# Beginning, conv sums' bank and last block of a hybrid recurrence and convolution block, reordered

**Profiler page.** The page is one execution under the profiler, slowest core; times in us unless marked ns, Lnnn a source line. Parts: engine busy times, 40 slices in busy tenths (PEclk is TensorE's granted clock), DMA queues, the critical chain, the costliest instruction groups (busy, mean ns, idle before and its releaser), DMA issues.

```text
span 385.6 us, 6534 instructions; the slowest of 8 cores (384.0 to 385.6 us)
## 1 busy us (share of the span) xinstructions
PE 325.1 (84%) x1884; PEld 163.9 (43%) x1884; DVE 239.1 (62%) x406; ACT 223.8 (58%) x414; POOL 40.0 (10%) x99
## 2 busy tenths in 40 slices
PE   0299361999999799999998999999998999669992
PEld 0178131454444355454443454544443445234440
DVE  3425642058996567389984674689745558466654
ACT  3529703379767644788866455787546343667421
POOL 0650201000110001000201011000000021000011
PEclk9999886599999999999999999999999999899998
DMA  7999999993023232520040523000103145200114
GB/s 129 231 173 217 208 171 173 210 183 60 3 82 82 71 96 109 164 55 3 33 130 0 139 82 132 35 1 3 54 0 111 57 163 142 77 2 2 56 54 163
DMA packets 10114, 37.20 MB, mean 96 GB/s; under 512 B 1248, under 2 KB 1376, under 8 KB 9312
## 3 DMA queue, kind: packets, MB, share of 16 engines
q1 hardware_dynamic: 6624, 24.12, 20.6%
q0 software_dynamic: 3312, 12.65, 18.9%
q10 hardware_dynamic: 144, 0.02, 0.0%
HBM read 38.94 MB, written 8.39 MB: 123 GB/s over the span
## 4 chain that ended last, share of the span: by engine, by line
PE 69%; ACT 14%; issue 7%; DVE 4%; DMA 3%; POOL 1%; ACTq 1%; SPq 0%; POOLq 0%; DVEq 0%
PE ps L293 38%; PE ps L398 14%; PE ps L318 5%; DMA on<-x 3%; ACT Rbf L605 2%; PE ps L272 2%; DVE xn L806 2%; PE ps L308 2%; ACT sa L528 1%; ACT sx L644 1%; PE tr L256 1%; ACT em L591 1%; ACT sa L537 1%; PE sx L387 1%; PE tr L330 1%
## 5 line engine op out<-in xcount | busy, mean ns | idle before, releaser
L293 PE MATMUL ps<-hT,wg 128*128 128x512 bf16 x640 | 147.3, 381 | 5.7 <-ACT sa L659 5.6
L293 PEld LDWEIGHTS ps<-hT,wg 128*128 128x128 bf16 x640 | 61.5, 98 | 76.4 <-issue 9.5
L398 PE MATMUL ps<-wout,mixT 128*128 128x512 bf16 x256 | 57.2, 379 | 0.6 <-DVE mixT L941 0.6
L293 PE MATMUL ps<-hT,wp 128*128 128x512 bf16 x224 | 57.1, 407 | 0.1
L398 PEld LDWEIGHTS ps<-wout,mixT 128*128 128x128 bf16 x256 | 24.7, 98 | 29.4 <-issue 2.2
L293 PEld LDWEIGHTS ps<-hT,wp 128*128 128x128 bf16 x224 | 22.5, 104 | 27.8 <-issue 8.5
L659 ACT ACTIVATE sa<-ps 128x512 f32<-128x512 f32 x32 | 18.7, 597 | 15.7 <-PE ps L293 11.8
L806 DVE SCALAR_TENSOR_TENSOR xn<-xa,rstd,gbc 128x1024 bf16<-128x1024 f32 x12 | 15.4, 1280 | 14.8 <-POOL rstd L1123 6.6
L560 ACT COPY ktok<-tr 128x512 bf16<-128x512 bf16 x16 | 9.3, 583 | 25.2 <-PE tr L330 24.9
L855 DVE CAST_PREDICATED scm<-cb_sb,sx 128x512 bf16<-128x512 uint16 x16 | 10.9, 686 | 19.9 <-PE sx L341 19.9
L318 PE MATMUL ps<-wp,hT 128*128 128x512 bf16 x96 | 22.7, 379 | 0.0
(11 more groups left out here) (123 smaller groups left out, 494.6 us busy)
## 6 DMA issues: line engine op xcount, KB each, us to landing
xa<-x SPq DMA_DIRECT2D x10, 512.0 KB, 5.7
on<-x SPq DMA_DIRECT2D x10, 512.0 KB, 5.1
wg<-w_g POOLq DMA_DIRECT2D x5, 1024.0 KB, 43.5
bb<-x SPq DMA_DIRECT2D x8, 512.0 KB, 4.2
out<-on SPq DMA_DIRECT2D x8, 512.0 KB, 2.7
out<-bb SPq DMA_DIRECT2D x8, 512.0 KB, 2.7
wp<-w_p POOLq DMA_DIRECT2D x12, 256.0 KB, 11.9
wout<-w_out POOLq DMA_DIRECT2D x1, 2048.0 KB, 69.2
```

What stands on the lines that cost most here:

```text
L293: ins = pe.matmul(bank[:], w, hT[j % 2][:, k, :], start=(k == 0), stop=(k == 7))
L398: ins = pe.matmul(bank[:], mixT[:, k, i * 128:(i + 1) * 128], wout[:, k, hf * 512:(hf + 1) * 512], start=(n == 0), stop=(n == 7))
```

**Starting point.**

- measured times, us: 388.53 median (386.41, 388.53, 439.28)
- profiled execution, us: 387.42
- its span, us: 385.6 (cores 384.0 to 385.6)
- mean granted TensorE clock: 0.960 to 0.969
- busy, us (share of span): TensorE: 325.1 (84%)
- VectorE: 239.1 (62%)
- ScalarE: 223.8 (58%)
- GpSimd: 40.0 (10%)
- chain that ended last: TensorE 69%, ScalarE 14%, issue 7%, VectorE 4%, DMA 3%

**Computes.**

```python
h = rmsnorm(x, norm_gain)                       # x: (2048, 1024) on each core, float32
q, f_logit, v, z_a, u, gate_b, gate_c, z_b = split(h @ w_in)   # 8 groups of 512 columns
f = lb + (1 - lb) * sigmoid(f_logit);  k = 1 - f
# 4 heads of 128, chunks of 64 rows:
S_t = diag(f_t) S_{t-1} + k_t v_t^T;   o_t = S_t^T q_t
o_a = grouped_rmsnorm(o, hgrn_norm_gain, 4) * silu(z_a)
y = gate_b * causal_depthwise_conv(gate_c * u, conv_w)         # width 3
o_b = grouped_rmsnorm(y, conv_norm_gain, 8) * silu(z_b)
out = rmsnorm(x + concat(o_a, o_b) @ w_out, final_norm_gain)
```

**Change tried.** It does these things:

- The two gain rows come as 128 ready copies of the row, loaded as they stand, where one row was broadcast over the partitions.
- GpSimd begins to issue the weights when tile 0 of x has landed, not tile 1. Tiles 1 to 3 stay on SyncE's queue; tile 1 has a semaphore of its own.
- In the first block ScalarE squares tiles 4 to 7 ahead of the copies of k, VectorE normalises them in another order among scans, k and q, and TensorE transposes tile 6 ahead of the first tokens of k.
- The sums of the conv norm go to the bank `tr` instead of the ring `sx`, in all blocks, and one of them is issued one projection earlier; in the full blocks some steps of VectorE and one square of ScalarE change places.
- In the last block the projections, products and sums are in another order on TensorE, ScalarE and VectorE, and two small Ln activations stand where their table can be loaded early.
- The last block's output norm is squared by halves of a tile, its rstd is made on ScalarE (Identity, Ln, Exp) instead of GpSimd, and the last tile is scaled and stored in halves.

```diff
--- before.py
+++ after.py
@@ -86,7 +86,8 @@
         rstd = sb("rstd", [128, NT], F32)
-        ss2 = sb("ss2", [128, NT], F32)
+        ss2 = sb("ss2", [128, NT - 4], F32)
+        ss3 = sb("ss3", [128, 8], F32)
         rstd2 = sb("rstd2", [128, NT], F32)
@@ -129,13 +130,14 @@
         d_xa = [sem(f"d_xa{i}") for i in range(NXA)]
-        d_xp = [sem(f"d_xp{i}") for i in range(6)]
+        d_xp = [sem(f"d_xp{i}") for i in range(7)]
         d_xo = [sem(f"d_xo{i}") for i in range(4)]
...
+        a_r2 = sem("a_r2")
         a_tab, a_exp, a_ssq, a_ln0, a_rstd, a_hT = (
@@ -163,9 +165,9 @@
-            if 2 <= t <= 7:
-                return d_xp[t - 2], 16
-            return d_xa[t % 2], 16 * (1 if t < 2 else t // 2 - 2)
+            if 1 <= t <= 7:
+                return d_xp[t - 1], 16
+            return d_xa[t % 2], 16 * (1 if t == 0 else t // 2 - 2 - t % 2)
@@ -222,15 +224,16 @@
                 t = 4 * j + i
-                sp.wait_ge(v_fin, t + 1)
-                sp.dma_start(out=out_d[t * 128:(t + 1) * 128, :], in_=xout[i]).then_inc(d_out[i], 16)
+                for hf, half in enumerate((slice(0, D),) if t < NT - 1 else (slice(0, 512), slice(512, D))):
+                    sp.wait_ge(v_fin, t + hf + 1)
+                    sp.dma_start(out=out_d[t * 128:(t + 1) * 128, half], in_=xout[i][:, half]).then_inc(d_out[i], 16)
             load_x(0)
-            sp.dma_start(out=gbc[:], in_=ng_d.partition_broadcast(128)).then_inc(d_gbc, 16)
+            sp.dma_start(out=gbc[:], in_=ng_d).then_inc(d_gbc, 16)
             for t in range(1, 4):
...
             sp.wait_ge(d_w[GU], 16)
-            sp.dma_start(out=fgbc[:], in_=fg_d.partition_broadcast(128)).then_inc(d_fgbc, 16)
+            sp.dma_start(out=fgbc[:], in_=fg_d).then_inc(d_fgbc, 16)
             for j in range(NB):
@@ -242,7 +245,7 @@
             for i in range(4):
-                sp.wait_ge(d_out[i], 16 * NB)
+                sp.wait_ge(d_out[i], 16 * NB + (16 if i == 3 else 0))
@@ -380,11 +383,11 @@
             def sum_c(j, c):
-                bank, prev = sx.put(("sc2", j, c))
+                bank, prev = tr.put(("sc2", j, c))
                 if prev:
...
                 pe.wait_ge(a_csq, 4 * j + c + 1)
-                pe.matmul(bank[:], avg64, csq[:], start=True, stop=True).then_inc(sx.full, 1)
+                pe.matmul(bank[:].bitcast(F32), avg64, csq[:], start=True, stop=True).then_inc(tr.full, 1)
@@ -413,12 +416,11 @@
             inproj(0, GQ, 3)
+            transposes(6)
             k_tokens(0, 0)
-            transposes(6)
-            k_tokens(0, 1)
             transposes(7)
-            k_tokens(0, 2)
-            k_tokens(0, 3)
+            for i in range(1, 4):
+                k_tokens(0, i)
             for j in range(NB - 1):
@@ -460,8 +462,8 @@
                 inproj(j, GZA, 1)
+                sum_c(j, 3)
                 inproj(j, GZA, 2)
-                sum_c(j, 3)
                 inproj(j, GZA, 3)
@@ -489,25 +491,25 @@
             sum_o(j, 0)
-            update(j, 1)
             sum_c(j, 0)
             inproj(j, GGC, 2)
+            update(j, 1)
+            inproj(j, GGB, 2)
             outputs(j, 1)
-            inproj(j, GGB, 2)
+            sum_c(j, 1)
+            inproj(j, GU, 3)
             sum_o(j, 1)
             update(j, 2)
-            sum_c(j, 1)
-            inproj(j, GU, 3)
+            inproj(j, GGC, 3)
             outputs(j, 2)
-            inproj(j, GGC, 3)
+            inproj(j, GGB, 3)
             sum_o(j, 2)
             update(j, 3)
-            inproj(j, GGB, 3)
-            outputs(j, 3)
             sum_c(j, 2)
             inproj(j, GZB, 0)
+            outputs(j, 3)
+            inproj(j, GZB, 1)
             sum_o(j, 3)
-            inproj(j, GZB, 1)
             sum_c(j, 3)
@@ -536,6 +538,28 @@
                                accum_out=ss2[:, t:t + 1]).then_inc(a_ssq2, 1)
+
+            def square_last(i, hf):
+
+                t = 4 * (NB - 1) + i
+                half = slice(hf * 512, (hf + 1) * 512)
+                act.wait_ge(v_add, 2 * t + hf + 1)
+                if i == 0 and hf == 0:
+                    act.wait_ge(v_mix, 8 * NB)
+                act.wait_ge(a_ssq2, t + i + hf)
+                act.activation(out=junk[:, half], in_=xout[i][:, half], func=AF.Square,
+                               accum_out=ss3[:, 2 * i + hf:2 * i + hf + 1]).then_inc(a_ssq2, 1)
+
+            def rstd_last(i):
+                act.wait_ge(a_ssq2, 4 * (NB - 1) + 2 * i + 2)
+                act.activation(out=ss3[:, 2 * i:2 * i + 1], in_=ss3[:, 2 * i:2 * i + 1], func=AF.Identity,
+                               scale=1.0 / D, bias=epsb[:, 0:1]).then_inc(a_r2, 1)
+                act.wait_ge(a_r2, 3 * i + 1)
+                act.activation(out=ss3[:, 2 * i + 1:2 * i + 2], in_=ss3[:, 2 * i + 1:2 * i + 2], func=AF.Ln,
+                               scale=1.0 / D, bias=ss3[:, 2 * i:2 * i + 1]).then_inc(a_r2, 1)
+                act.wait_ge(a_r2, 3 * i + 2)
+                act.activation(out=rstd2[:, NT - 4 + i:NT - 3 + i], in_=ss3[:, 2 * i + 1:2 * i + 2], func=AF.Exp,
+                               scale=-0.5).then_inc(a_r2, 1)
@@ -639,13 +663,14 @@
                 n = 4 * j + c
-                bank, full = sx.get(("sc2", j, c))
-                act.wait_ge(sx.full, full)
-                act.activation(out=bank[:], in_=bank[:], func=AF.Ln, bias=epsb[:, 0:1]).then_inc(a_cln, 1)
+                bank, full = tr.get(("sc2", j, c))
+                sums = bank[:].bitcast(F32)
+                act.wait_ge(tr.full, full)
+                act.activation(out=sums, in_=sums, func=AF.Ln, bias=epsb[:, 0:1]).then_inc(a_cln, 1)
                 act.wait_ge(a_cln, n + 1)
...
                     act.wait_ge(v_cn, n)
-                act.activation(out=rsc[:], in_=bank[:], func=AF.Exp, scale=-0.5).then_inc(a_crs, 1)
+                act.activation(out=rsc[:], in_=sums, func=AF.Exp, scale=-0.5).then_inc(a_crs, 1)
@@ -661,7 +686,7 @@
             act.activation(out=pd[:, 21:22], in_=epsb[:], func=AF.Ln).then_inc(a_tab, 1)
-            act.wait_ge(v_ini, 3)
+            act.wait_ge(v_ini, 4)
             square_x(0)
@@ -676,33 +701,31 @@
                 tanh_f(0, h)
-            log_f(0, 0)
-            log_f(0, 1)
-            log_f(0, 2)
-            log_f(0, 3)
+            for h in range(4):
+                log_f(0, h)
+            copy_v(0, 0)
+            copy_v(0, 1)
             exps(0, 0)
-            for i in range(4):
-                copy_v(0, i)
+            copy_v(0, 2)
+            copy_v(0, 3)
+            square_x(4)
             exps(0, 1)
+            square_x(5)
             exps(0, 2)
-            square_x(4)
+            copy_hT(4)
             exps(0, 3)
-            square_x(5)
-            copy_hT(4)
-            copy_k(0, 0)
             square_x(6)
-            copy_k(0, 1)
             square_x(7)
             copy_hT(6)
-            copy_k(0, 2)
-            copy_k(0, 3)
+            for i in range(4):
+                copy_k(0, i)
             for j in range(NB - 1):
...
                         copy_k(j, i)
+                    if j and i == 1:
+                        square_out(4 * j - 1)
                     tanh_f(j + 1, i)
-                    if j and i == 0:
-                        square_out(4 * j - 1)
                 log_f(j + 1, 0)
@@ -766,6 +789,7 @@
             copy_k(j, 3)
+            act.activation(out=pd[:, 22:23], in_=epsb[:], func=AF.Ln).then_inc(a_tab, 1)
             copy_u(j, 1)
@@ -773,25 +797,28 @@
             rstd_c(j, 0)
+            square_y(j, 1)
             state(4 * j + 2)
-            square_y(j, 1)
             square_o(j, 1)
+            rstd_c(j, 1)
+            copy_u(j, 3)
             rstd_o(j, 1)
-            copy_u(j, 3)
-            rstd_c(j, 1)
             state(4 * j + 3)
...
             rstd_o(j, 2)
+            rstd_c(j, 2)
             square_o(j, 3)
-            rstd_c(j, 2)
+            square_y(j, 3)
             rstd_o(j, 3)
-            square_y(j, 3)
             rstd_c(j, 3)
...
                 silu(j, k)
+            act.activation(out=pd[:, 23:24], in_=epsb[:], func=AF.Ln).then_inc(a_tab, 1)
             for i in range(4):
-                square_out(4 * j + i)
+                for hf in range(2):
+                    square_last(i, hf)
+                rstd_last(i)
@@ -951,22 +978,28 @@
             def final(t):
-                dve.wait_ge(p_rstd2, t + 1)
+                if t < NT - 4:
+                    dve.wait_ge(p_rstd2, t + 1)
+                else:
+                    dve.wait_ge(a_r2, 3 * (t - NT + 4) + 3)
                 if t == 0:
                     dve.wait_ge(d_fgbc, 16)
-                dve.scalar_tensor_tensor(out=xout[t % 4], in0=xout[t % 4], scalar=rstd2[:, t:t + 1],
-                                         in1=fgbc[:], op0=ALU.mult, op1=ALU.mult).then_inc(v_fin, 1)
+                for half in ((slice(0, D),) if t < NT - 1 else (slice(0, 512), slice(512, D))):
```

(53 more changed lines are left out.)

**Forecast.** TensorE was taken to bound the kernel, except in the first 70 us and the last block. Terms +4 -12 -3 -0.7 -1 = -12.7, of which 12 was taken: 376.5 us from 388.5, range 371 to 384.

**Effect.** The edit saved 6.3% of the run time.

The kernel after takes 363.45 us (median of 362.58, 362.67, 364.22 and 410.39) against 388.12 us before (median of 386.41, 387.70, 388.53 and 439.28). One run of each kernel, the 410.39 and the 439.28 us, fell in a slower state and is left out of the ratio. The ratio is 0.937, 95% interval 0.931 to 0.943, so 24.4 us or 6.3% less. The prediction had 376.5 us, with a range of 371 to 384: the direction was right, the size half of what came, and the time lies outside the range.

The account below looks back on a forecast made before the run.

Parts of the forecast that it names:

- Tiles 4 to 7: First block: squaring all four tiles ahead of the copies brings the next block's forget projection to 57 to 58 us, 12 less.
- The beginning: Kernel start: early weights delay tiles 1 to 3, so the forget projection begins about 4 us later (1 to 6).
- the strongest other side: Weights and x contend, tiles land up to 12 us late; with a last-block stall about 397 us; slower had 0.05.
- The full blocks: Three full blocks: a bank of their own for the conv sums gives about 1 us less.
- The last block: Last block: more projections between small products, a conv sums' bank and an early table load give about 3 us less.
- the tail: End of the last block: half squares and ScalarE's own rstd shorten the square and GpSimd steps, 0.7 us less.

**Why the prediction was wrong.**

The main cause of the 24.4 us is the order of the first block's work on tiles 4 to 7. With that order alone put back, on TensorE, ScalarE and VectorE together, the kernel took 377.37 us instead of 363.45, 13.9 us of the 24.4. In the trace before, tile 6 was squared at 57.63 us, behind a copy of k for which ScalarE waited 9.92 us, and tile 7 at 63.29, behind the next copy; each then went through GpSimd's rstd (the reciprocal root of the tile's mean square) and VectorE while TensorE stood idle for 4.4 us. In the trace after, they are squared at 45.39 and 46.61 us, and the next block's forget projection starts at 56.37 instead of 69.73 us.

The forecast was 12 us less, with a range of 371 to 384 us. It had this main step right and failed in two others: it took the beginning for a loss, and it priced the three full blocks by the wrong line of the diff. Step by step:

- **Tiles 4 to 7, forecast 12 us less: right.** Walking the orders gave 43, 46, 52 and 54 us for the four transposes and 57 to 58 us for the forget projection; they came at 42.11, 46.33, 51.26, 53.11 and 56.37. The walk was counted from an unchanged start, and the start in the profiled core was 1.1 us earlier. From the first forget projection to that of the next block it took 35.8 us against 48.0, 12.2 less. That forget projection itself then took 8.75 us instead of 9.82, at a granted clock of 0.80 instead of 0.72, which makes the stretch up to the first value tile of block 1 shorter by 13.3 us.
- **The beginning, forecast 4 us later: wrong, and it went the other way.** The step that failed said that the early weights would hold up tiles 1 to 3 by about 4 us, and that ready copies of the gain row would help little against it. Over the eight cores the first forget projection started at a median of 19.94 us, against 21.77 before: 1.8 us earlier. Two runs take the parts apart. With the weights begun late again and the copies kept, the start was 19.65 us, 2.1 earlier than before, and the time 362.99 us, the same within the interval as with early weights; the early weights cost the start 0.3 us, or 1.0 against the latest of the other runs with the same beginning (20.06 to 20.66). With the gain row broadcast again and the weights kept early, the start moved to 23.03 us and the time to 365.96 us: beside early weights the ready copies are worth 2.4 to 3.1 us at the start, and 2.3 to 2.5 us at the end. That start is 1.3 us later than before, where broadcast and late weights go together. So the early weights are a loss, as forecast, but of 0.3 to 1.3 us and not 4, and the copies, put at little, give more than they take. A hint was in the profile: from 5 to 10 us the DMA engines of the kernel before moved 107 GB/s, from 10 to 15 us 265. That row alone could also mean that the queues were empty; what decided it was the broadcast with the weights already queued, which still got 128 GB/s. The Trainium skill ("DMA: Bandwidth & Descriptors", section "Queues, rings and completion order") says that a DMA engine takes turns, packet by packet, between the queues it has work for. As an estimate from that rule, with packets of equal cost, the weights would take about half of the engines while tiles 1 to 3 are fetched; begun 5.1 us earlier (a median of 6.25 against 11.34 us over the cores) they delay the start by 0.3 to 1.0 us. What hid the rest was not tried; over the cores, tile 3 is squared at a median of 15.41 us with the late weights and 15.70 with the early ones. The contention that was named as the strongest other side, with tiles up to 12 us late and 397 us, did not come: tiles 4 to 7 are squared without a wait for DMA.
- **The full blocks, forecast 1 us less for the conv sums' bank: the term was mis-sized, they gave 5.8 us.** The bank was the wrong thing to price. With the sums of these blocks back in the shared banks the kernel took 364.57 us, about 1 us more, and the noise does not exclude zero. The line of the diff that mattered moved the fourth sum of the conv norm ahead of one projection: with it put back alone the kernel took 368.06 us, 4.6 more. Before, ScalarE had to wait for that sum, and Ln, Exp, a table load of 1.28 us and the first SiLU followed before a projection bank came free; TensorE waited up to 1.9 us for it in each of three blocks. The trace before showed this as TensorE's largest wait in the full blocks, 5.6 us, and the forecast did not name it. The move pays in full only because VectorE also makes the last conv product earlier, ahead of the last head norm: with that put back alone the kernel took 365.28 us and TensorE waited 2.0 us for the product's square and 1.5 us for the SiLU again. Given to the kernel before without it, the earlier sum gained about 2.1 us in the full blocks. The other new orders there took away waits of 2.4 us on the copies of the states and 0.9 us on those of k, and brought one of 4.5 us on a gate product; these were not tried alone.
- **The last block, forecast 3 us less: 3.5 us; the tail, forecast 0.7: 0.8 us.** Both are read from the traces. TensorE's waits in the last block fell from 7.8 us (3.8 for ScalarE's rstd of the heads, 1.7, 0.8, 0.7, 0.5 and 0.3 for others) to 4.6 us, of which 2.9 is one wait for the first SiLU. No run took the last block's parts one by one, so how its 3.5 us divide among order, bank and early table load is open.

The two failed terms, the beginning forecast at +4 us where the profiled cores show -1.1, and the full blocks at -1 where they show -5.8, make 9.9 us of the 12.5 between the forecast change (12) and that of the span (24.5). The rest is 1.3 us of the tiles' part, 0.5 of the last block, 0.1 of the tail, and the 0.7 us that the forecast took off its own sum.

**What to carry to other kernels.**

Look for the largest wait of the busiest engine in each stage before pricing a diff, and then for the line in the diff that touches the chain in front of it; one small matrix product moved by one place, in three blocks, gave 4.6 us here, while its new bank gave about 1 us or nothing. On an engine with a fixed order, work that nothing holds back (a square of a tile long landed) must not stand behind an instruction that waits for another engine: here the order that did this to two tiles, with the steps on TensorE and VectorE that belong to it, cost 13.9 us. When a DMA stretch moves far fewer bytes than the next one, suspect the form of the transfer in it, and test it with other work already in the queues.

**What the runs showed of the hardware.**

- A gain row of 4 KB broadcast to 128 partitions by DMA held a core's DMA at 107 to 135 GB/s from 5 to 10 us over the eight cores (116 to 128 with weights beside it), at busy shares from 0.68 to 1.01; with the same 512 KB as ready copies it was 235 to 262 GB/s, at shares of 0.96 to 1.02. Tile 3 of x, behind it in the queue, was squared at a median of 18.79 us with the broadcast and early weights and 15.70 with the copies.
- The weights, begun 5.1 us earlier on a second queue beside tiles 1 to 3 of x, delayed the work that needs those tiles by 0.3 to 1.0 us beside the ready copies. Beside the broadcast, begun 7.3 us earlier (a median of 5.96 against 13.23 us), they delayed it by 1.3 us.
- The granted clock was lower where TensorE had been idle more: over the stretch from 38 to 70 us it was 0.76 with TensorE busy 14.2 us of 32, and 0.84 with 24.6 us of 32. In the forget projection behind such idle time the weight loads followed each other by 0.43 us (70.16, 70.59, 71.01 us in the trace before), while at the full clock eight products of 512 columns take 1.73 us, 0.216 each: the levels of 1.2 and 2.4 GHz.
